# Attention shift folded into a 65-row score pass, output units begun in attention, and three MLP units side by side

### What does this kernel compute?

```python
# fox_mixer: forgetting attention, 8 heads of 64
F = cumsum(log_f, axis=1)
s = einsum("bqhd,bkhd->bhqk", q, k) * (d ** -0.5)
s = s + (F[..., :, None] - Fk[..., None, :])
s = where(kpos <= qpos, s, -inf)
p = softmax(s, axis=-1);  o = einsum("bhqk,bkhd->bqhd", p, v)

# layer
h = rmsnorm(x, pre_attn_g);  proj = h @ w_in              # 1024 -> 2312
out_a = swa_sink_mixer(...)                                # 8 heads, sliding window
out_b = fox_mixer(...)
mix = concatenate([out_a, out_b]) @ w_out                  # 1024 -> 1024
x = x + rmsnorm(mix, post_attn_g)
y = conv_ffn(rmsnorm(x, pre_ffn_g), w_up, conv_w, conv_b, w_down)   # up to 2 x 2816, conv 3, gelu(a) * g, down
x = x + rmsnorm(y, post_ffn_g)
```

### Which lines change?

- The shift is no longer a product of its own. The second pass (low parts of the queries) takes 65 rows: 64 rows of high key parts and one row of -1, against 64 rows of low query parts and one row that holds the shift. The product of low keys by low queries falls away.
- For this the high key rows are copied by GpSimd into tiles of their own from head 1 on, four pieces of 64x512 a head. The shift, made as a column on VectorE, goes to DRAM and comes back as a row, by two stores and a load in the SyncE queue behind the head's values; for head 0 TensorE transposes it.
- In attention VectorE takes the high part of 2 of 6 groups where it took 3 of 6. It and ScalarE now split the attention's results as heads end, and the first 5 output weights.
- TensorE begins 3 output units (7 of their 8 steps each) among the last groups of attention and ends them behind the last head. The other 5 follow in the second block.
- The first 3 up units run side by side, step by step.
- At the end, the Ln table is loaded ahead, the last root stands between the copies, and half of the stores go out by ScalarE's queue.
- Sliding heads start 6 quarter-steps later, splits and loads of the x blocks are placed anew, and the last key block's part of the bound is taken inside the forgetting heads for 6 heads where it was 4.

```diff
+OUT_BEGUN, OUT_SPLIT, OUT_LOADED = 3, 5, 10
+OUT_BANKS = (7, 4, 2)
+Y_BANKS = (0, 1, 5, 6)
+SUM_BANK = 3
...
-    FIRST_QUARTER, HEAD_QUARTERS = 14, 25
-    AT = {"R": (0,), "T": (4,), "C": (8,), "S": (12,), "O": (18,), "D": (22, 23, 24)}
+    FIRST_QUARTER, HEAD_QUARTERS = 20, 25
+    AT = {"R": (0,), "T": (4,), "C": (8,), "S": (12,), "O": (18,), "D": (21, 23, 24)}
+    EARLY_HEADS = 2
...
-    LATE_X = {g: (H // 2 + n // TB, BLOCKS[-1] * TB + n % TB) for n, g in enumerate((2, 3, 4, 8, 9, 10, 14, 15))}
-    SUMS_AT = LAST - 5
+    LATE_X = {(h - EARLY_HEADS) * PER_HEAD + 3 + 2 * t: (h, BLOCKS[-1] * TB + t) for h in range(EARLY_HEADS, H) for t in range(TB)}
+    SUMS_AT = LAST - 4
     RING, LAG = 4, 2
+    HIGH_BY_DVE = [g for g in range(NG) if g % PER_HEAD in (0, 2)]
+    HIGH_BY_ACT = [g for g in range(NG) if g % PER_HEAD not in (0, 2)]
+    SPLIT_O = {8: 0, 14: 1, 20: 2, 26: 3, 22: 4, 34: 5, 44: 6}
+    O_ORDER = [SPLIT_O[g] for g in sorted(SPLIT_O)]
+    SPLIT_W = {18: 0, 24: 1, 30: 2, 44: 3}
...
+                def pass_shift(h):
+
+                    sp.wait_ge(shift_made, h + 1)
+                    to = dram["shifts"][h]
+                    by_query = to.rearrange("(e n o) -> n e o", e=2, o=1)
+                    single = lambda tile: tile.bitcast(F32).rearrange("p (e o) -> p e o", o=1)
+                    sp.dma_start(by_query[HALO:], single(shifts), allow_slow_non_contiguous=True).then_inc(shift_out, 16)
+                    sp.dma_start(by_query[0:HALO], single(halo_shifts), allow_slow_non_contiguous=True).then_inc(shift_out, 16)
+                    sp.wait_ge(shift_out, 32 * h)
+                    sp.dma_start(q_ll[HD:HD + 1, h].bitcast(F32), to.rearrange("(o n) -> o n", o=1)).then_inc(shift_in, 16)
...
+                    pass_shift(h)
+                for n in range(RAWS, OUT_LOADED):
+                    sp.wait_ge(out_w_lo, n - RAWS + 1)
+                    source = dram["w_out"][n] if n < KD else dram[("w_a", "w_g")[n - KD]][0]
+                    sp.dma_start(c["weights"][:, n - RAWS], source).then_inc(c["weights_in"][n - RAWS], 16)
...
+                for h in range(1, H):
+                    for piece in range(4):
+                        e, cols = piece // 2, slice(piece % 2 * UNIT // 2, (piece % 2 + 1) * UNIT // 2)
+                        if h >= 2:
+                            pool.wait_ge(scored, 2 * PER_HEAD * (h - 1))
+                        pool.wait_ge(fk_in[h % 2][e], h // 2 * 16 + 16)
+                        nc.gpsimd.tensor_copy(k_rows[h % 2][e][0:HD, cols],
+                                              k_hl[h % 2][0:HD, piece * UNIT // 2:(piece + 1) * UNIT // 2].bitcast(F32)).then_inc(rows_copied, 1)
...
+                    if g in SPLIT_W:
+                        out_weights_high(SPLIT_W[g])
+                    if g in SPLIT_O:
+                        o_high(SPLIT_O[g])
...
-                def diagonal(h):
+                def shift_columns(h):
 
                     dve.wait_ge(col_done, h + 1)
                     if h >= 2:
-                        dve.wait_ge(scored, 2 * PER_HEAD * (h - 1))
-                    wide = lambda tile, n: tile.rearrange("p (e o) -> p e o", o=1).to_broadcast([n if n < P else P, PARTS_OF_OWN, n])
-                    eye = lambda n: c["ident"][0:n, 0:n].rearrange("p (o n) -> p o n", o=1).to_broadcast([n, PARTS_OF_OWN, n])
-                    on_diagonal = halves(fox_shift[:, h % 2])
-                    nc.vector.scalar_tensor_tensor(on_diagonal[:, :, HALO:], wide(col[:], P), c["F_ref8"][:, h:h + 1], eye(P), ALU.add, ALU.mult)
-                    nc.vector.scalar_tensor_tensor(on_diagonal[0:HALO, :, 0:HALO], wide(col_halo[:], HALO), c["F_ref8"][0:HALO, h:h + 1], eye(HALO),
-                                                   ALU.add, ALU.mult).then_inc(shift_done, 1)
+                        dve.wait_ge(shift_out, 32 * (h - 1))
+                    nc.vector.tensor_scalar(shifts, col[:], c["F_ref8"][:, h:h + 1], None, ALU.add)
+                    nc.vector.tensor_scalar(halo_shifts, col_halo[:], c["F_ref8"][0:HALO, h:h + 1], None, ALU.add).then_inc(shift_made, 1)
+
+                def first_shift_row():
+
+                    dve.wait_ge(topT, 2)
+                    nc.vector.tensor_scalar(q_ll[HD:HD + 1, 0], ps[0:1, TOPS, 0:Q], c["F_ref8"][0:1, 0:1], None, ALU.add).then_inc(shift_made, 1)
...
+                def fox_first_pass(u, h, t, offset, cols):
+                    if t == 0:
+                        if h == 0:
+                            pe.wait_ge(first_keys, 3)
+                            pe.wait_ge(fq_in[0], 16 * 3)
+                        else:
+                            pe.wait_ge(fq_in[1], 16 * 6)
+                    if t % HALF == 0:
+                        pe.wait_ge(fk_in[h % 2][t // HALF], h // 2 * 16 + 16)
+                    if offset == 0:
+                        if u >= len(SCORE_BANKS):
+                            pe.wait_ge(fox_exp_done, u - len(SCORE_BANKS) + 1)
+                        elif u in (0, 4):
+                            pe.wait_ge(v_lo_done, NT)
+                        else:
+                            pe.wait_ge(side_read, len(TURN))
+                    scores = score_bank(u)[:, offset:offset + cols.stop - cols.start]
+                    nc.tensor.matmul(scores, k_hl[h % 2][:, t * P:(t + 1) * P], q_hh[:, h, cols], start=True, stop=False)
+
+                def fox_second_pass(u, h, t, offset, cols):
+                    if t == 0:
+                        pe.wait_ge(*((shift_in, 16 * h) if h else (shift_made, 1)))
+                    if h == 0 and t in (0, HALF):
+                        pe.wait_ge(rows_of_keys_in[0][t // HALF], 16)
+                        pe.wait_ge(fox_made, 3 + t // HALF)
+                    if h and t % 4 == 0:
+                        pe.wait_ge(rows_copied, (h - 1) * 4 + t // 4 + 1)
+                    scores = score_bank(u)[:, offset:offset + cols.stop - cols.start]
+                    rows = k_rows[h % 2][t // HALF][0:HD + 1, t % HALF * P:(t % HALF + 1) * P]
+                    i = nc.tensor.matmul(scores, rows, q_ll[0:HD + 1, h, cols], start=False, stop=t not in NEAR_ENDS)
+                    if t in NEAR_ENDS:
+                        i = causal_part(nc, c, scores, t)
+                    if offset + cols.stop - cols.start == Q:
+                        i.then_inc(scored, 1)
+
                 def fox_score(g):
-                    for u, h, t, offset, cols in tiles(g):
-                        if t == 0:
-                            if h == 0:
-                                pe.wait_ge(fq_in[0], 16 * 4)
-                                pe.wait_ge(fox_made, 1)
-                            else:
-                                pe.wait_ge(fq_in[1], 16 * 8)
-                        if t % HALF == 0:
-                            pe.wait_ge(fk_in[h % 2][t // HALF], h // 2 * 16 + (48 if t == 0 and h % 2 == 0 else 16))
-                        if offset == 0:
-                            if u >= len(SCORE_BANKS):
-                                pe.wait_ge(fox_exp_done, u - len(SCORE_BANKS) + 1)
-                            elif u in (0, 4):
-                                pe.wait_ge(v_lo_done, NT)
-                            else:
-                                pe.wait_ge(side_read, len(TURN))
-                        keys = slice(t * P, (t + 1) * P)
-                        last = offset + cols.stop - cols.start == Q
-                        scores = score_bank(u)[:, offset:offset + cols.stop - cols.start]
-                        if late_group(g):
-                            if offset == 0:
-                                nc.tensor.matmul(halves(score_bank(u)[:, 0:Q]), minus[:], spread(fox_shift[:, h % 2, QC:Q], 2), start=True, stop=False)
-                        nc.tensor.matmul(scores, k_hl[h % 2][:, keys], q_hh[:, h, cols], start=not late_group(g), stop=False)
-                        i = nc.tensor.matmul(scores, k_hl[h % 2][:, keys], q_ll[:, h, cols], start=False, stop=late_group(g) and last and t not in NEAR_ENDS)
-                        if not late_group(g):
-                            if t == 0:
-                                pe.wait_ge(shift_done, h + 1)
-                            i = nc.tensor.matmul(scores, minus[:], fox_shift[:, h % 2, cols], start=False, stop=t not in NEAR_ENDS)
-                        if t in NEAR_ENDS:
-                            i = causal_part(nc, c, scores, t, stop=last)
-                        if last:
-                            i.then_inc(scored, 1)
+                    if g == 0:
+                        for tile in tiles(g):
+                            fox_first_pass(*tile)
+                        for tile in tiles(g):
+                            fox_second_pass(*tile)
+                        return
+                    for tile in tiles(g):
+                        fox_first_pass(*tile)
+                        fox_second_pass(*tile)
...
```

(115 more changed lines are left out.)

291 lines of the change are left out of this document (164 added, 127 removed).

### Where does the old version spend its time?

The page is one execution under the profiler, slowest core; times in us unless marked ns, Lnnn a source line. Parts: engine busy times, 40 slices in busy tenths (PEclk is TensorE's granted clock), DMA queues, the critical chain, the costliest instruction groups (busy, mean ns, idle before and its releaser), DMA issues. The chain is left out here.

```text
span 658.9 us, 14830 instructions; the slowest of 8 cores (649.6 to 658.9 us)
## 1 busy us (share of the span) xinstructions
PE 599.3 (91%) x4672; PEld 577.8 (88%) x4672; DVE 445.8 (68%) x877; ACT 302.8 (46%) x562; POOL 50.0 (8%) x113
## 2 busy tenths in 40 slices
PE   2999989899999999997999994968999999999990
PEld 2689989899999999896889994967999999999990
DVE  3794324565675776667578876657897777777755
ACT  4643223423243222112566675655665555665533
POOL 1034021110111110001000000000000000000000
PEclk9999989899999999899999998886999999999996
DMA  8949857344555452197858740841565555555302
GB/s 243 265 106 291 222 149 196 120 149 129 163 158 149 141 147 85 46 231 193 243 174 257 222 157 20 278 157 33 161 212 203 174 178 169 189 177 179 125 1 64
DMA packets 61459, 107.98 MB, mean 164 GB/s; under 512 B 5544, under 2 KB 43464, under 8 KB 59848
## 3 DMA queue, kind: packets, MB, share of 16 engines
q1 hardware_dynamic: 59208, 104.90, 53.6%
q10 hardware_dynamic: 2176, 2.13, 1.1%
HBM read 86.54 MB, written 20.35 MB: 162 GB/s over the span
## 5 line engine op out<-in xcount | busy, mean ns | idle before, releaser
L1356 PE MATMUL front_banks<-all_parts,front_x_room 128*128 128x256 f32 (+1 forms) x768 | 108.9, 292 | 0.0
L1356 PEld LDWEIGHTS front_banks<-all_parts,front_x_room 128*128 128x128 f32 x768 | 99.1, 192 | 0.4
L1706 ACT ACTIVATE all_parts<-all_raw 128x1024 fp32r<-128x1024 f32 x61 | 64.4, 1059 | 38.1 <-PE mlp_units L148 19.3
L1786 DVE TENSOR_TENSOR all_parts<-all_raw,all_parts 128x1024 fp32r<-128x1024 f32 x61 | 74.0, 1221 | 4.2 <-ACT all_parts L1706 4.2
L1168 DVE SCALAR_TENSOR_TENSOR attention_fox_top<-front_banks,front_negF,attention_fox_top 128x130 f32<-128x130 f32 (+1 forms) x120 | 48.6, 413 | 38.9 <-PE front_banks L1466 28.3
L146 PE MATMUL front_banks<-front_x_room,all_parts 128*128 128x256 f32 (+1 forms) x224 | 70.8, 316 | 0.0
L938 ACT ACTIVATE front_own_x<-front_banks,attention_negF 128x130 f32<-128x130 f32 (+1 forms) x128 | 49.8, 424 | 43.1 <-PE front_banks L1527 23.3
L148 PE MATMUL front_banks<-front_x_room,all_parts 128*128 128x256 f32 (+1 forms) x224 | 67.6, 302 | 0.0
L147 PE MATMUL front_banks<-front_x_room,all_parts 128*128 128x256 f32 (+1 forms) x224 | 67.6, 302 | 0.0
L146 PE MATMUL mlp_units<-mlp_h_hi,all_parts 128*128 128x260 f32 x192 | 56.4, 294 | 7.5 <-DVE mlp_h_lo L1821 7.0
L148 PE MATMUL mlp_units<-mlp_h_hi,all_parts 128*128 128x260 f32 x192 | 55.3, 288 | 0.0
(11 more groups left out here) (266 smaller groups left out, 1640.7 us busy)
## 6 DMA issues: line engine op xcount, KB each, us to landing
all_raw<-w_a SPq DMA_DIRECT2D x22, 512.0 KB, 4.6
all_raw<-w_g SPq DMA_DIRECT2D x22, 512.0 KB, 4.5
all_raw<-w_down SPq DMA_DIRECT2D x22, 512.0 KB, 3.9
v_parts<-all_first_parts SPq DMA_DIRECT2D x16, 512.0 KB, 4.0
all_parts<-v_parts SPq DMA_DIRECT2D x16, 512.0 KB, 6.7
all_parts<-k_parts SPq DMA_DIRECT2D x15, 512.0 KB, 4.8
all_raw<-w_own SPq DMA_DIRECT2D x14, 512.0 KB, 10.6
front_own_x<-xT SPq DMA_DIRECT2D x6, 1024.0 KB, 7.3
```

Of the source, the lines that this page charges most:

```text
L1356: i = nc.tensor.matmul(value_banks(n)[:, e, 0:cols.stop - cols.start], x[:, p % 2, k, t * P:(t + 1) * P], w[:, k, cols], start=first, stop ...
L1706: nc.scalar.activation(w_hi[n % PARTS], raw[:, n % RAWS], ACT.Copy).then_inc(w_hi_done, 1)
L1786: nc.vector.tensor_tensor(w_lo[n % PARTS], raw[:, n % RAWS], w_hi[n % PARTS].bitcast(F32), ALU.subtract).then_inc(w_lo_done, 1)
```

### What were the times without the change?

| what | value |
|---|---|
| time, 3 runs | 657.93, 659.44, 701.9 us (median 659.44) |
| profiled execution | 660.41 us; span of its slowest core 658.9 us (cores 649.6 to 658.9) |
| TensorE busy over the span | 599.3 us (91%) in 4672 matmuls |
| VectorE, ScalarE, GpSimd busy | 445.8 us (68%), 302.8 us (46%), 50.0 us (8%) |
| granted TensorE clock, cores | 0.962 to 0.970 |
| first and last exponential of the forgetting heads | 305.5 and 399.9 us |
| last matmul of attention, first matmul of the output units | 403.39 and 411.62 us |
| table load of ScalarE before the last root | 1.28 us, from 646.54 us |
| values and keys in the forgetting heads | 14 transfers of 512 KB each, 6.6 and 4.8 us from issue to landing |

### Faster or slower?

The kernel now needs 12.8% more time.

The change made the kernel slower: 743.15 us (median of 4 runs, 742.0 to 744.72), a ratio of 1.128 to the kernel before, with a 95% interval of 1.124 to 1.133. The ratio is to the two executions of the kernel before at 657.93 and 659.44 us, and leaves out two at 686.77 and 701.9 us that were in a slower state of the chip. The range of the prediction was 627 to 648 us.

A forecast was written before the change was run, and what follows sets the result against it. The prediction took TensorE to set the pace in the forgetting heads, busy 38.5 of 40 us. Savings of 8 + 7 + 4 + 3 + 1 = 23 us gave 636 us, range 627 to 648 us.

The forecast's parts named there:

- the strongest way to the other side: Forgetting heads: seven heads wait 4 us for shifts queued behind 2 MB, GpSimd's copies slow VectorE; 664 us (within 2%: 0.12).
- 96 x 0.119 = 11.4 us of TensorE on the path, of which I count 8: Forgetting heads: removing 96 shift products at 0.119 us each saves 11.4 us; 8 us counted, as VectorE already fills 81%.
- 7 us for the begun output units: Between attention and output units: 72 of 192 output matmuls move into attention, mostly into the 7.9 us wait; 7 us off.
- 4 us for the three up units side by side: First up units: three side by side use the time the first waits for each step of low parts; 4 us.
- 3 us for the end: The 19 us end loses its 1.28 us table load, half the copies ahead of the root, some store issues; 3 us.
- The first pass of head 0 no longer waits: 1 us: Start of the forgetting heads: head 0's first pass no longer waits for its shift; 1 us off.

### Why was the prediction wrong?

The main cause: each head's shift is stored as a column, 260 elements of 4 bytes that fall side by side into 1040 bytes of DRAM, and such a store takes 13.4 to 19.0 us to land (19.0 us from 336.59 to 355.63 us, 13 us of it without a packet moving). Little hides it, since a head's shift is made two groups into the head before it. TensorE waited 76.7 us for it in 6 waits, and 17.7 us for a load of key rows issued just ahead of the first such store; and with the pauses the granted clock of the heads was 0.66 to 0.69 on average from 340 us on. With the row made by TensorE and VectorE instead, and the rest kept, the kernel took 664.84 us in place of 743.15 us. That the packed 4-byte form is what is slow was seen with an added store that nothing used: 256 elements side by side in 1 KB took 14.5 us, the same 256 elements 512 bytes apart at most 3.4 us.

- The trip of the shift was seen, and put in as the strongest way to the other side, but with the wrong mechanism and size: 4 us a head for a place behind 2 MB in the queue, 664 us in all, which is still within 2%; slower by over 2% had a chance of 4%. The waits were 12.8 us a head. The place was the small part of it: the same 1040 bytes stored as one run at the same place landed in 2.0 us (665.87 us in all), while the column stored from ScalarE's queue, with nothing ahead, took 16.8 us (727.08 us in all, 16 us less than behind the values). The form of the store was in the diff, and no row of the profile priced it; the sum should have left room for that.
- The step "96 x 0.119 = 11.4 us of TensorE on the path, of which I count 8" failed. Even with the trip gone and the row made early (650.71 us), the heads took 109.0 us against 94.4 us, though TensorE had 664 matmuls in them in place of 726. Of the 14.6 us, 8.9 us lie in the first head and 5.7 us in the other seven. Putting 96 matmuls back into that kernel cost about 1.6 us in all, and 2.9 us in the heads on average over the cores. Busy 96% of a stretch didn't mean that a product less is 0.12 us less: the profile before also showed VectorE at 32.6 of 40 us, and the change gave it splits of weights and results. In the last full stretch of the better order VectorE was busy 17.4 of 20 us and TensorE 17.7 us, at full clock. That VectorE now sets the pace there is what these rows suggest; no run took its work away, so it isn't shown. The granted clock of the last seven heads, 0.94 where it was 1.00, is another reason that no run parts from it.
- What short waits do to the clock was left out. With the row made by TensorE but late, TensorE waited 8.5 us in 5 waits of up to 2.0 us; behind them the granted clock was 0.50, that is 1.2 GHz, for some 10 us in each of four heads, and 21 matmuls filled 4 us that hold 34 at full clock. The same work in an order with the row earlier was 14 us faster (664.84 to 650.71 us); in the last seven heads the same 595 matmuls took 13.0 us less of busy time, at a clock of 0.94 in place of 0.80. The Trainium skill (TensorE: Matmul & The Clock Gate, What's actually happening) says that the clock has these two levels, and here stretches stand at 0.50 and at 1.00.
- The terms outside the heads were right in kind, and somewhat small. 7 us for the begun output units, 4 us for the three up units side by side and 3 us for the end make 14 us; from the last exponential to the end it went from 259.0 to 241.1 us, 17.9 us less. The wait of 7.9 us ahead of the output units is gone, and these run at a granted clock of 1.00 where it was 0.89. No run parts this sum into its three terms.
- "The first pass of head 0 no longer waits: 1 us" saw only the start. The heads start at 298.3 us in place of 305.5 us, 7.2 us earlier (the new places of the sliding heads and splits act there too, and no run parts them). But the second pass now waits for a load of high key rows that the sum left out: 17.7 us in the changed kernel, and still 5.8 us with the row made early. There the first head took 22.7 us in place of 13.8 us, and the second head's first exponential started at 320.9 us in place of 319.3 us: the early start was spent.
- GpSimd had the time: 28 copies took 19.2 us in all. With the rows made by TensorE, VectorE's cast took 511 ns on average in the heads against 424 ns before, and its subtraction 727 against 700 ns. Over 14 and 40 of them that is 1.2 + 1.1 us: a small cost, if the copies are its cause.

### What carries over to other kernels?

A column of SBUF is turned into a row by TensorE, or made a row first and stored as one run; 4-byte elements are not scattered side by side into DRAM where someone waits for them. A trip that must end before the next stage is put on the chain of waits with the time of its own form, however few its bytes, and first asked how early its input exists. Work taken off the busiest engine counts only as far as the next engine lets it, and a new wait of 1 to 2 us in each stage can cost more than it lasts, since the clock stays low behind it.

### What did the hardware show that was not expected?

- 256 4-byte writes into the same 1 KB of DRAM took 14.5 to 18.3 us to be confirmed, and at most 3.4 us (8.8 to 10.0 us right behind 1 MB of values) when each fell 512 bytes from the next. The packets can end long before: with 260 elements in 1040 bytes, none was recorded for 13 us while the semaphore was still open.
- Other transfers are held up with such a store: the load of key rows issued at 310.48 us, 0.6 us ahead of the first one, was waited for until 324.36 us, a wait of 17.7 us; without the store the wait was 6.2 us. With the stores in ScalarE's queue the wait was 17.2 us, so another queue did not spare it.
- Issuing the spread or packed store right behind two transfers of 512 KB held SyncE for 3.9 to 6.2 us, where the same issue took 0.36 us some 4 us behind them.
